# First loads of a hybrid decoder layer on Trainium2: one issuing queue, or two

## The chip, the cores and the metric

The kernel runs on the 8 cores of one Trainium2 chip, each core with its own copy of the weights and its own eighth of the tokens. The metric is the device time in microseconds of the slowest core. No core waits for another, but all of them read from memory at the same moments.

## What is computed

One decoder layer: a pre-RMSNorm, one combined input projection, two attention mixers (banded causal attention with sinks, and a mixture of dilated windows), an output projection, and a squared-ReLU MLP. Cut to what matters at the start:

```python
hn = rms_norm(h, attn_norm_gain[layer])            # x / rms(x) * gain
proj = hn @ w_in[layer]                            # (2048, 1024) @ (1024, 2304)
qa, ka, va, qb, kb, vb = jnp.split(proj, SPLITS, axis=-1)
qa = apply_partial_rope(rms_norm(qa, q_norm_a[layer]), cos, sin)   # cos, sin from positions
...
h = h + mix @ w_out[layer]
h = h + jnp.square(jax.nn.relu(rms_norm(h, gain2) @ w_up)) @ w_down
```

## The kernel before

Every core holds 11 tiles of 128 tokens. A product in float32 is made of three products of rounded parts: both the weights and x are split into a rounded part (`w_hi`, `xT_hi`) and what is left (`w_lo`, `xT_lo`), and a `chunk` multiplies one tile of x with two pieces of `w_in` (128 x 1024 each, 512 KB). The RMSNorm gain is multiplied into the weights; the row factor 1/rms is applied when a product is read out.

The order of the work is written out by hand in `schedule()`: one list of steps, which each engine walks through, doing those steps that are its own. Engines wait for each other by semaphores, so what stands earlier in the list of an engine holds up what stands behind it. The list begins:

- `angles` (VectorE, L887 to L902): from the positions, the angles for rope, a chain of 15 small instructions;
- `rope` (ScalarE, L674, L675): sine and cosine; then `tables`, the second load of an activation table (L679);
- `weigh` 0 and 1 (GpSimd, L814): the gain into the second halves (REST, columns 512 to 1023) of pieces 0 and 1;
- `scale` 0 and 1 (VectorE, L908): the gain into their first halves (FIRST, columns 0 to 511);
- `begin` 0 and 1 (ScalarE L683, VectorE L913): the first halves split into `w_hi` and `w_lo`;
- `turn_x` (0, 0): TensorE transposes the first half of x tile 0 (L1098, four blocks), ScalarE rounds it (L727), VectorE subtracts (L956);
- `warm`: 12 transposes of the identity that keep TensorE busy (L1234); ahead of everything it does 54 of them (L1091);
- `chunk` (0, 0): the first half of the first product (L1139 to L1141), which needs both `begin` pieces and `turn_x` (0, 0);
- then `piece` 0 and 1 (L693, L920: the second halves split), the second half of tile 0, more `warm`, the first half of x tile 1, and `chunk` (0, 1).

So three loads of 256 KB are needed for the first product: FIRST of `w_in` piece 0, FIRST of piece 1, and FIRST of x tile 0. Below they are called w0F, w1F and x0F, and the second halves w0R, w1R and x0R.

Before the change SP (SyncE) issues every load: positions, gains, then w0F, w1F, x0F, w0R, w1R, x0R, then x tiles 1 and 2, piece 2, x tiles 3 and 4, and further pieces as their buffers come free. ScalarE issues none.

Of the kernel before, what the change touches and what calls it, by code (L numbers as in the profile page):

```python
# [96 lines left out]
def wait(eng, sem, count):  # L97

    if count > 0:
        eng.wait_ge(sem, count)  # L100
# [14 lines left out]
def items(u, group):  # L115
    first = ITEMS * u + 4 * (group == "b")
    return list(range(first, first + 4))
# [7 lines left out]
def score_pieces(gi):  # L125

    _, group, _, g = item(gi)
    if group == "a":
        return [[(0, g + 1), (2 + g, 2)]]
    return [[(5 + 3 * g, 3), (g, 1)], [(1, 4)] if g == 0 else [(0, 1), (2, 3)]]  # L130
# [218 lines left out]
def split_phase(nc, x, x_columns, positions, attn_gain, w_in, w_out, mlp_gain, w_up, w_down, head_consts, own_mask,  # L349
# [8 lines left out]
    FIRST, REST = slice(0, D // 2), slice(D // 2, D)  # L358
# [3 lines left out]
    with ExitStack() as ctx:  # L362
        def sb(name, shape, dt=F32):
            return ctx.enter_context(nc.sbuf_tensor(name, shape, dt))

        def sem(name):
            return ctx.enter_context(nc.semaphore(name))
# [4 lines left out]
        stage = sb("w_stage", [P, STAGES_1, D])  # L372
# [24 lines left out]
        pos = sb("pos", [P, TILES], I32)  # L397
# [3 lines left out]
        attn_gains = sb("attn_gains", [P, KT])  # L401
# [21 lines left out]
        pos_landed, freqs_set, gain_landed, const_landed = sem("pos_landed"), sem("freqs_set"), sem("gain_landed"), sem("const_landed")  # L423
# [5 lines left out]
        w_landed = [sem(f"w_landed{b}") for b in range(STAGES_1)]  # L429
        w_hi_done, w_lo_done = sem("w_hi_done"), sem("w_lo_done")  # L430
        x_begun, w_begun = sem("x_begun"), [sem(f"w_begun{w}") for w in range(2)]
# [49 lines left out]
        def x_tile(*load):  # L481
            return x_ring[X_LOADS.index(load) % X_RING]
# [9 lines left out]
        def summed(eng, j):  # L492

            if j in SUMMED_DVE:
                eng.wait_ge(x_sumsq_dve, SUMMED_DVE.index(j) + 1)
            else:
                eng.wait_ge(x_sumsq, SUMMED_ACT.index(j) + 1)
# [23 lines left out]
        def source(w):  # L521
            if w < IN_PIECES:
                return w_in[w]
            if w < IN_PIECES + OUT_PIECES:
                return w_out[w - IN_PIECES]
            kind, f = mlp_pieces[w - IN_PIECES - OUT_PIECES]
            return w_up[f] if kind == "up" else w_down[f]

        def pairs(n, b):

            kind, _, t0, nt = GROUPS[n]
            return [raw_slot(kind, t0 + t) + 2 * b for t in range(nt)]

        def qk_parts(n, b):


            kind, _, t0, nt = GROUPS[n]
            own = (slice(0, HD), slice(HD, P))
            out = []
            for e in range(2):  # L540
                if kind == "q":

                    hi, lo = (qT[:, 2 * b + e, part, :] for part in range(2))
                    if b == 1:
                        hi, lo = (r.rearrange("p (h t q) -> p h t q", h=2, t=Q_TILES) for r in (hi, lo))
                    out.append((own[e], [hi[own[e]], hi[own[1 - e]]], [lo[own[e]], lo[own[1 - e]]]))
                else:
                    keys = (kT_b if kind == "k_b" else kT_a)[:, e, t0 * P:(t0 + nt) * P]
                    out.append((own[e], [keys[own[e], :]], [keys[own[1 - e], :]]))
            return out  # L550
# [41 lines left out]
        def neg_mask(gi, k):  # L592

            _, group, _, g = item(gi)
            if group == "a":
                first = P * len(KEYS_A[0]) * g
                return a_rows[:, first:first + P * len(KEYS_A[g])]
            return own_rows[:] if k == 0 else near[:, BANK * g:BANK * (g + 1)]
# [12 lines left out]
        @block.sync  # L611
        def _(sp):
            def load_x(*load):
                n = X_LOADS.index(load)
                if n >= X_RING:
                    kind, j = X_LOADS[n - X_RING]
                    if kind == "rows":
                        summed(sp, j)
                    else:
                        sp.wait_ge(x_lo_done, j - TURNED + 1)  # L620
                    if j < TURNED:
                        sp.wait_ge(t_done, use["turn_x", j, 1] + 1)
                kind, j = load
                sp.dma_start(x_tile(*load), x[j] if kind == "rows" else x_columns[j - TURNED]) \
                    .then_inc(x_landed[n % X_RING], 16)

            def load_w(w):

                wait(sp, w_lo_done, w - STAGES_1 + 1)
                sp.dma_start(stage[:, w % STAGES_1, :], source(w)).then_inc(w_landed[w % STAGES_1], 16)  # L630

            sp.dma_start(pos[:], positions).then_inc(pos_landed, 16)

            sp.dma_start(attn_gains[:], attn_gain).then_inc(gain_landed, 16)
            for cols, x_sem, w_sems in ((FIRST, x_begun, w_begun), (REST, x_landed[0], w_landed)):
                for w in range(2):
                    sp.dma_start(stage[:, w, cols], w_in[w][:, cols]).then_inc(w_sems[w], 16)
                sp.dma_start(x_tile("rows", 0)[:, cols], x[0][:, cols]).then_inc(x_sem, 16)
            load_x("rows", 1)
            load_x("rows", 2)  # L640
            load_w(2)
            load_x("rows", 3)
            load_x("rows", 4)
            load_w(3)
            load_w(4)
            load_x("columns", 5)
            sp.dma_start(head_rows[:], head_consts.to_broadcast([P, 4 * HD + HEADS_A])).then_inc(const_landed, 16)
            load_x("rows", 5)
            load_w(5)
            for j in range(6, TILES):  # L650
                load_x("columns", j)
                load_x("rows", j)
            sp.dma_start(near[:], near_mask.bitcast(BF16)).then_inc(masks_landed, 16)
            sp.dma_start(a_rows[:], a_mask.bitcast(BF16)).then_inc(masks_landed, 16)
            sp.dma_start(own_rows[:], own_mask).then_inc(masks_landed, 16)
            for w in range(6, PIECES_1):
                if w == PIECES_1 - 2:

                    sp.wait_ge(t_done, use["turn_qk", GROUP_AT["k_b", UNITS - 1, 8], 0] + 1)
                    for t in range(Q_TILES):  # L660
                        sp.dma_start(h[:, t, :], x[t]).then_inc(own_landed, 16)

                    last = items(UNITS - 1, "a")[-1]
                    sp.wait_ge(s_done, scores_before[last] + len(score_pieces(last)))
                    sp.dma_start(mlp_gain_row, mlp_gain.to_broadcast([P, D])).then_inc(own_landed, 16)
                load_w(w)

        @block.scalar
        def _(act):
            nc.scalar.preload_act_table_set("trig_and_small")  # L670

            def rope():
# [882 lines left out]
```

## Time and profile before

| | |
|---|---|
| median of 3 runs | 507.96 us (507.24 to 508.88) |
| profiled execution | 508.7 us; span of its slowest core (core 1) 506.9 us |
| spans of the 8 cores | 503.2 to 506.9 us |
| TensorE busy | 490.9 us of the span of core 1, 97% |
| ScalarE / VectorE / GpSimd busy | 49% / 60% / 25% |
| DMA over the span | 60.23 MB, mean 119 GB/s |

The page shows one execution on the slowest core. It gives busy time by engine, the span in 40 slices, DMA queues, the chain of work that ended last, and the costliest groups of instructions. The trace can also be asked for a stretch in order of time on any core, for the issue and landing of a load, and for each engine's busy time and the granted TensorE clock in a stretch.

### The profile page before, as it was taken

The numbers are of one execution on the slowest core, as the hardware profiler recorded it, in microseconds if no ns is written. First come the engines' busy times: TensorE is split into PE (matmuls) and PEld (weight loads), VectorE is DVE, ScalarE is ACT, GpSimd is POOL, SyncE is SP. The second block draws the span as 40 slices with busy tenths as digits, with TensorE's granted clock in tenths as the row PEclk, the third lists the DMA queues.
The fourth block names the chain that finished last, engine by engine and source line by source line (L and its number), as shares of the span: only waits on it lengthen the run. The fifth ranks groups of instructions, "written<-read, shape, count | busy, mean of one in ns | idle before, by whom it ended". The sixth has DMA issues, their size and how long they took to land. (4 is left out here: it accounts for less than half of the span.)

```text
span 506.9 us, 9483 instructions; the slowest of 8 cores (503.2 to 506.9 us)
## 1 busy us (share of the span) xinstructions
PE 490.9 (97%) x3619; PEld 464.8 (92%) x3619; DVE 305.6 (60%) x591; ACT 246.9 (49%) x464; POOL 129.1 (25%) x280
## 2 busy tenths in 40 slices
PE   7999799999999999999999999999999999999996
PEld 6999799999999999998998888999989998899885
DVE  4468757777349664587677556355555555555553
ACT  3565843645335633547454352544454445454540
POOL 1375865563435450335405000000000000000000
PEclk9899979999999999999999999999999999999999
DMA  6953922211003010032220410465655566555622
GB/s 140 304 168 146 293 103 84 84 44 43 0 2 125 2 43 2 1 124 85 84 85 2 150 59 1 163 211 172 203 183 189 173 200 194 179 175 180 193 81 83
DMA packets 17757, 60.23 MB, mean 119 GB/s; under 512 B 2224, under 2 KB 2480, under 8 KB 17712
## 3 DMA queue, kind: packets, MB, share of 16 engines
q1 hardware_dynamic: 17712, 59.63, 36.3%
q8 instruction: 29, 0.48, 0.4%
q14 instruction: 16, 0.13, 0.1%
HBM read 58.57 MB, written 1.05 MB: 118 GB/s over the span
## 5 line engine op out<-in xcount | busy, mean ns | idle before, releaser
L1139 PE MATMUL proj_ps<-w_hi,xT_hi 128*128 128x256 f32 x456 | 134.6, 295 | 1.3 <-DVE v_a L978 0.7
L1141 PE MATMUL proj_ps<-w_hi,xT_lo 128*128 128x256 f32 x456 | 130.0, 285 | 0.0
L1140 PE MATMUL proj_ps<-w_lo,xT_hi 128*128 128x256 f32 x456 | 130.0, 285 | 0.0
L1358 DVE TENSOR_TENSOR w_lo<-w_stage,w_hi 128x1024 fp32r<-128x1024 f32 x60 | 73.5, 1225 | 31.5 <-ACT w_hi L1335 31.5
L1139 PEld LDWEIGHTS proj_ps<-w_hi,xT_hi 128*128 128x128 f32 x456 | 88.5, 194 | 2.4 <-issue 1.1
L1140 PEld LDWEIGHTS proj_ps<-w_lo,xT_hi 128*128 128x128 f32 x456 | 88.5, 194 | 0.1
L1141 PEld LDWEIGHTS proj_ps<-w_hi,xT_lo 128*128 128x128 f32 x456 | 88.3, 194 | 0.0
L1335 ACT ACTIVATE w_hi<-w_stage 128x1024 fp32r<-128x1024 f32 x60 | 63.2, 1053 | 30.4 <-PE s_ps L1407 29.4
L1256 PE MATMUL up_ps<-xT_hi,w_hi 128*128 128x256 f32 (+1 forms) x272 | 76.6, 282 | 0.5 <-PEq L362 0.3
L1258 PE MATMUL up_ps<-xT_hi,w_lo 128*128 128x256 f32 (+1 forms) x272 | 76.5, 281 | 0.0
L1257 PE MATMUL up_ps<-xT_lo,w_hi 128*128 128x256 f32 (+1 forms) x272 | 76.5, 281 | 0.0
L1256 PEld LDWEIGHTS up_ps<-xT_hi,w_hi 128*128 128x128 f32 x272 | 51.8, 191 | 2.3 <-issue 1.0
L1257 PEld LDWEIGHTS up_ps<-xT_lo,w_hi 128*128 128x128 f32 x272 | 51.8, 190 | 1.2
L1258 PEld LDWEIGHTS up_ps<-xT_hi,w_lo 128*128 128x128 f32 x272 | 51.9, 191 | 0.0
L744 ACT ACTIVATE own_rows<-proj_ps,x_inv 128x128 f32<-128x128 f32 (+1 forms) x57 | 21.7, 381 | 45.0 <-PE proj_ps L1141 44.6
L1345 ACT ACTIVATE relu<-up_ps 128x256 f32<-128x256 f32 x32 | 12.3, 385 | 57.0 <-PE up_ps L1258 57.0
L1367 DVE CAST hidden_hi<-hidden 128x256 fp32r<-128x256 f32 x32 | 9.4, 294 | 49.8 <-ACT hidden L1347 49.8
L814 POOL TENSOR_TENSOR w_stage<-w_stage,attn_gains 128x1024 f32<-128x1024 f32 (+1 forms) x18 | 33.2, 1860 | 16.9 <-DMA w_stage<-w_in_in 16.9
L1098 PE MATMUL t_ps<-ident,probs 128*128 128x128 f32 x216 | 32.8, 275 | 1.9 <-DMA probs<-x_in 1.9
L920 DVE TENSOR_TENSOR w_lo<-w_stage,w_hi 128x1024 fp32r<-128x1024 f32 (+1 forms) x22 | 28.3, 1298 | 10.2 <-ACT w_hi L693 9.9
L774 ACT ACTIVATE probs<-probs,neg_max 128x1024 f32<-128x1024 f32 (+2 forms) x32 | 28.9, 905 | 7.7 <-DVE neg_max L1044 7.7
L843 POOL TENSOR_TENSOR g_tmp<-g_root 128x8 f32<-128x8 f32 (+2 forms) x18 | 4.7, 259 | 109.6 <-ACT g_root L753 105.0
(143 smaller groups left out, 920.3 us busy)
## 6 DMA issues: line engine op xcount, KB each, us to landing
w_stage<-w_up_in SPq DMA_DIRECT2D x32, 512.0 KB, 3.8
w_stage<-w_down_in SPq DMA_DIRECT2D x32, 512.0 KB, 4.7
w_stage<-w_in_in SPq DMA_DIRECT2D x16, 512.0 KB, 4.7
w_stage<-w_out_in SPq DMA_DIRECT2D x8, 512.0 KB, 3.3
probs<-x_in SPq DMA_DIRECT2D x6, 512.0 KB, 7.8
mix<-x_in SPq DMA_DIRECT2D x4, 512.0 KB, 11.1
w_stage<-w_in_in SPq DMA_DIRECT2D x4, 256.0 KB, 7.2
v_b<-x_columns_in SPq DMA_DIRECT2D x2, 512.0 KB, 7.9
```

Of the source, the lines that this page charges most:

```text
L774: nc.scalar.activation(row, row, ACT.Exp, scale=-1.0, bias=neg_max[:, gi % PROBS, last:last + 1], accum_out=den[:, gi % DENS:gi % DENS + 1 ...
L814: nc.gpsimd.tensor_tensor(blocks, blocks, by, ALU.mult).then_inc(w_scaled, 1)
L920: nc.vector.tensor_tensor(lo[:, cols], stage[:, w % STAGES_1, cols], hi[:, cols].bitcast(F32), ALU.subtract) \
L1098: ins = nc.tensor.transpose(t_ps[:, tu % 2, k, :], rows[:, (first + k) * P:(first + k + 1) * P], ident[:])
L1139: nc.tensor.matmul(out, xT_hi[:, t, k, :], hi[:, :, k, :], start=(k == 0), stop=False)
L1140: nc.tensor.matmul(out, xT_hi[:, t, k, :], lo[:, :, k, :], start=False, stop=False)
L1141: ins = nc.tensor.matmul(out, xT_lo[:, t, k, :], hi[:, :, k, :], start=False, stop=(k == KT - 1))
L1256: nc.tensor.matmul(out, w_hi[:, k, :], rows_hi[:, :, k, :], start=(k == 0), stop=False)
L1257: nc.tensor.matmul(out, w_hi[:, k, :], rows_lo[:, :, k, :], start=False, stop=False)
L1258: ins = nc.tensor.matmul(out, w_lo[:, k, :], rows_hi[:, :, k, :], start=False, stop=(k == KT - 1))
L1335: nc.scalar.activation(w_hi[:, (IN_PIECES + n) % SLOTS, :], stage[:, k % STAGES_2, :], ACT.Copy) \
L1358: nc.vector.tensor_tensor(w_lo[:, slot, :], stage[:, k % STAGES_2, :], w_hi[:, slot, :].bitcast(F32), ALU.subtract).then_inc(w_lo_done, 1)
```

## The change

ScalarE issues, ahead of its first table load, the two small loads and both halves of `w_in` piece 0. SP issues x0F, w1F, x0R, w1R, in this order, and then x tile 1 and the rest as before. Destinations, semaphores and all compute stay as they are.

```diff
-            sp.dma_start(pos[:], positions).then_inc(pos_landed, 16)
-
-            sp.dma_start(attn_gains[:], attn_gain).then_inc(gain_landed, 16)
             for cols, x_sem, w_sems in ((FIRST, x_begun, w_begun), (REST, x_landed[0], w_landed)):
-                for w in range(2):
-                    sp.dma_start(stage[:, w, cols], w_in[w][:, cols]).then_inc(w_sems[w], 16)
                 sp.dma_start(x_tile("rows", 0)[:, cols], x[0][:, cols]).then_inc(x_sem, 16)
+                sp.dma_start(stage[:, 1, cols], w_in[1][:, cols]).then_inc(w_sems[1], 16)
             load_x("rows", 1)
...
         @block.scalar
         def _(act):
+            act.dma_start(pos[:], positions).then_inc(pos_landed, 16)
+            act.dma_start(attn_gains[:], attn_gain).then_inc(gain_landed, 16)
+            for cols, w_sems in ((FIRST, w_begun), (REST, w_landed)):
+                act.dma_start(stage[:, 0, cols], w_in[0][:, cols]).then_inc(w_sems[0], 16)
             nc.scalar.preload_act_table_set("trig_and_small")
```

## Rows read from the trace of the kernel before

**Rows 1.** The page: busy time of the engines, share of the span, instructions.
```profile
PE 490.9 (97%) x3619; PEld 464.8 (92%) x3619; DVE 305.6 (60%) x591; ACT 246.9 (49%) x464; POOL 129.1 (25%) x280
```

**Rows 2.** Spans of cores, with the mean granted TensorE clock.
```profile
core 0: 503.8 us, clock 0.995
core 1: 506.9 us, clock 0.990
...
core 4: 505.3 us, clock 0.993
core 5: 504.9 us, clock 0.993
```

**Rows 3.** Core 1 in order of time: start, duration, what, idle before and releaser.
```profile
1.77 0.38 SPq L632 DMA_DIRECT2D pos<-positions_in  x1
...
2.67 0.89 SPq L637 DMA_DIRECT2D w_stage<-w_in_in  x2
...
5.02 1.54 SPq L638 DMA_DIRECT2D probs<-x_in  x1
...
7.32 0.28 ACT L674 ACTIVATE sin<-sin 128x88 f32<-128x88 f32 x1 [4.28 <-DVE cos L902]
...
7.78 1.28 ACT L679 ACT_TABLE_LOAD   x1
...
9.08 0.63 ACT L683 ACTIVATE w_hi<-w_stage 128x512 fp32r<-128x512 f32 x1
...
9.60 0.69 DVE L908 TENSOR_TENSOR w_stage<-w_stage,attn_gains 128x512 f32<-128x512 f32 x1 [0.71 <-DMA w_stage<-w_in_in]
...
11.44 0.66 PE L1098 MATMUL t_ps<-ident,probs 128*128 128x128 f32 x4 [1.94 <-DMA probs<-x_in]
...
11.94 2.73 PE L1234 MATMUL up_ps<-ident 128*128 128x128 f32 x12
...
14.32 0.56 PE L1139 MATMUL proj_ps<-w_hi,xT_hi 128*128 128x256 f32 x1
```

**Rows 4.** Core 0, the same view around its first product.
```profile
10.95 0.66 PE L1098 MATMUL t_ps<-ident,probs 128*128 128x128 f32 x4 [0.27 <-DMA probs<-x_in]
...
11.44 1.47 PE L1234 MATMUL up_ps<-ident 128*128 128x128 f32 x12
...
13.11 0.36 PE L1139 MATMUL proj_ps<-w_hi,xT_hi 128*128 128x256 f32 x1 [0.20 <-DVE xT_lo L956]
```

**Rows 5.** Core 5, the same view.
```profile
9.74 1.29 DVE L913 TENSOR_TENSOR w_lo<-w_stage,w_hi 128x512 fp32r<-128x512 f32 x2 [1.25 <-ACT w_hi L683]
...
11.03 0.69 DVE L956 TENSOR_TENSOR xT_lo<-t_ps,xT_hi 128x512 fp32r<-128x512 f32 x1
...
11.87 0.35 PE L1139 MATMUL proj_ps<-w_hi,xT_hi 128*128 128x256 f32 x1 [0.20 <-DVE xT_lo L956]
```

**Rows 6.** Core 7, the same view: VectorE's subtractions with GpSimd at work beside them.
```profile
9.81 2.14 DVE L913 TENSOR_TENSOR w_lo<-w_stage,w_hi 128x512 fp32r<-128x512 f32 x2 [1.26 <-ACT w_hi L683]
...
12.70 0.36 PE L1139 MATMUL proj_ps<-w_hi,xT_hi 128*128 128x256 f32 x1 [1.66 <-DVE xT_lo L956]
```

**Rows 7.** Core 1, stretches: busy time of each engine, granted clock, DMA share, GB/s.
```profile
4.00:6.00 2.00, 2.00 (x15) 2.00 (x14) 1.72 (x9) 0.00 (x0) 0.00 (x0) 1.00 0.82 82
6.00:8.00 2.00, 2.00 (x21) 2.00 (x19) 1.15 (x5) 0.66 (x3) 0.00 (x0) 1.00 0.72 127
8.00:10.00 2.00, 1.51 (x14) 1.26 (x12) 1.09 (x2) 1.70 (x2) 0.00 (x0) 1.00 1.05 178
...
12.00:14.00 2.00, 2.00 (x11) 2.00 (x10) 0.90 (x2) 1.23 (x2) 1.94 (x2) 0.50 1.08 362
```

**Rows 8.** Core 1, DMA issues: the loads of w0F, positions; x0F, w0R: us to landing.
```profile
w_stage<-w_in_in SPq DMA_DIRECT2D x1, 256.0 KB, 5.5
...
pos<-positions_in SPq DMA_DIRECT2D x1, 5.5 KB, 1.6
...
probs<-x_in SPq DMA_DIRECT2D x1, 256.0 KB, 7.8
...
w_stage<-w_in_in SPq DMA_DIRECT2D x1, 256.0 KB, 7.9
```

**Rows 9.** Core 5, DMA issue at 4.08 us (w0R): us to landing.
```profile
w_stage<-w_in_in SPq DMA_DIRECT2D x1, 256.0 KB, 7.3
```

**Rows 10.** Transposes of x tile 3, cores 1, 5: ns min/median/max, first and last start.
```profile
L1098 PE MATMUL t_ps<-ident,mix x16: 272/272/273, 26.9 to 32.1; 128*128 128x128 f32 x16
...
L1098 PE MATMUL t_ps<-ident,mix x16: 272/272/273, 23.9 to 29.1; 128*128 128x128 f32 x16
```

## The prediction, made before the changed kernel was run

> **What bounds the kernel now.** I read the page first. TensorE is busy for 97% of the span [rows 1], so what counts is when it begins its first product and where it falls idle afterwards. The change touches nothing behind the first microseconds, so I then read the spans of the cores, and after that the first 15 us of several cores in order of time. The reader is to see three things there.
>
> First, the slowest core is an outlier. Core 1 ends at 506.9 us; cores 4 and 5, the next of these rows, at 505.3 and 504.9 [rows 2]. The profiled run took 508.7 us, which is 1.8 us over the span of core 1 and 0.74 us over the median of the runs.
>
> Second, the moment of the first product (L1139) differs by core: 14.32 us on core 1, 13.11 on core 0, 12.70 on core 7, 11.87 on core 5 [rows 3 to 6]. On core 5 no load sets it. ScalarE rounds from 9.08 us on, since it must first make sine and cosine and load a table [rows 3]; VectorE then subtracts twice and a third time for x, and the product follows 0.20 us later [rows 5]. That is the floor: about 11.9 us, 2.8 us behind 9.08. On cores 0 and 1 x0F is late. On core 1 it lands at 11.4 us (issued at 3.61, 7.8 to land [rows 8]), TensorE has been idle for 1.94 us, its granted clock then stands at 0.50 of full speed, which is the lower of its two levels, between 12 and 14 us [rows 7], and the 12 keep-warm transposes take 2.73 us [rows 3] where core 0 needs 1.47 [rows 4].
>
> Third, what lies behind the first product is a fixed length. The first transpose of x tile 3 comes 12.0 us behind it on core 5 and 12.6 on core 1 (26.9 - 14.3, some of it at the lower clock), and from there to the end core 5 needs 481.0 us, core 1 480.0 [rows 2, 3, 5, 10]. A later start is not made good; an earlier start than 11.9 us isn't to be had by loads.
>
> **The change part by part.**
>
> *Issue time.* SP issues a load every 0.45 us (two in 0.89 [rows 3]). Before, w0F is third, at 2.67 us, and x0F fifth, at 3.61. After, x0F leaves first at 1.77, w1F at 2.2, x0R and w1R at 2.7 and 3.1; ScalarE, which starts its list at the same 1.77, issues positions, gains, w0F at 2.67 and w0R at 3.1. So the first large load starts 0.90 us earlier, and all six are out by 3.6 us instead of 5.5. The trace has no load issued by ScalarE. I take SP's 0.38 to 0.45 us for each; the upper bound is SP's own slow issue of 1.54 [rows 3], which over four issues is 6.2 us. The cover is ScalarE's idle time of 4.28 us ahead of the sine [rows 3], less the first table load, which now follows the issues: with 0.45 each they end at 3.6, the table load at 4.9, and 2.4 us of cover stay. With 1.54 each everything behind moves by 1.9 us. I take nothing for it, since the slow issue of SP is its eighth and ScalarE makes only four.
>
> *Bandwidth.* Between 4 and 10 us core 1 moves 82 to 178 GB/s with its DMA engines 0.72 to 1.05 busy, and later, at a share of 1.08, 362 [rows 7]. So in this stretch they are hardly idle while they deliver little, with eight cores asking at once, and a queue waits in front of them: the six loads land one after the other. I therefore take it that the bytes come at the same rate as before, shifted by the 0.90 us. The other end, that two queues fill the idle share (0.28 between 6 and 8 us) and more, is the first rival.
>
> The rule of the Trainium skill is of the same side (DMA: Bandwidth & Descriptors, section "Issuing engines are not separate DMA queues"): loads from either engine run on the same 16 engines and interleave, and a second issuer only saves the time of issuing. By it, too, the rate stays; the page adds that each engine takes turns between the queues by packets (section "Queues, rings and completion order"). No row of this trace has two large queues side by side.
>
> *Order.* Before, the three needed loads are the first three of one queue. After, x0F and w1F are ahead on SP's queue while w0F and w0R share the engines with them. If the two take turns, w1F is complete only when about four loads of 256 KB have been delivered. The fourth of before (w0R) landed at 4.08 + 7.9 = 12.0 us on core 1 and 4.08 + 7.3 = 11.4 on core 5 [rows 8, 9]; less 0.90 that is 11.1 and 10.5 for w1F. Bounds: the second of before less 0.9 (9.60 - 0.9 = 8.7 on core 1 [rows 3]), and the fourth without any shift, 12.0.
>
> *What is queued behind it.* This is the expensive part. x0F stood last in the chain: transposes, rounding, one subtraction. w1F stands before it on VectorE: `scale` 1 waits for it, and behind that wait are `begin` 0, `begin` 1 and the subtraction for x. Four operations of 0.69 us and 0.20 make 2.96 us from its landing to the product [rows 3 to 5], where x0F needs 2.2 (10.95 to 13.11 on core 0 [rows 4]). w0R lands nearly together with w1F, so GpSimd multiplies beside VectorE: on core 7 the two subtractions took 2.14 us instead of core 5's 1.29 [rows 5, 6]. Between 0 and 0.85 us for that; I take 0.4.
>
> *Positions.* They now share the engines with x0F from the first packet on. Their landing (3.4 us on core 1 [rows 3, 8]) starts a chain that reaches the first rounding at 9.08 and the product at 11.9 at the earliest, 8.5 us later. Not earlier than before; at the latest when x0F is through, which by w0F's 5.5 us is 1.77 + 5.5 = 7.3, so 0 to 3.9 us later. In the forecast I take 1 us, as the small load can go in between; the product could then start at 12.9, hidden behind w1F.
>
> *Sum.* Core 1: 11.1 + 2.96 + 0.4 = 14.5 us for the first product, 0.2 later than now. x0F is early, so TensorE transposes directly after its warm-up, keeps warm, and then is idle for 2 to 3 us until w1F's chain is through; as 1.94 us of idle had the clock fall on core 1, I count the 12.6 of core 1 again, not 12.0. 14.5 + 12.6 + 480.0 = 507.1 us of span. Core 5: 10.5 + 2.96 + 0.4 = 13.9; + 12.0 + 481.0 = 506.9, two microseconds more than now. So the outlier stays about where it is and others join it; with eight cores near each other I take 507.2 for the slowest. Plus 1.8 this is 509.0 for the profiled run, 0.3 more than before. Against the median it is + 0.3 if the median moves as the profiled run does (508.3), and + 1.0 if late cores become the rule (509.0). I take 508.7.
>
> **The rivals.**
>
> *A. The loads come in time.* If the two queues together draw more than one did, or the small loads get through at once, w1F and w0F land by 9 us on all cores and the start is at the floor, 11.9 to 12.7 (the latter with GpSimd beside, as on core 7). The slowest core is then one like 4 or 5, at 505.3, and with the 1.8 the time is 507.1. For it: single cores drew much more than 178 GB/s later on, and the share of 0.72 leaves room. Against it: the low rate at a share near 1. Even so the gain is bounded to some 1.6 us of the profiled run, as cores that were never late end at 505 us.
>
> *B. Positions come late (the slower side).* If the engines take turns between the queues, each small packet of the positions waits for a 2 KB row of x0F. If they land over 2.1 us later (5.6 us plus 8.5 is the 14.1 that w1F gives), they set the start on every core: at 3.3 us later, 15.2. With 0.4 for GpSimd, TensorE idle for over 3 us and the clock down, 15.2 + 0.4 + 12.6 + 480.0 to 481.0 = 508.2 to 509.2 of span, 510.0 to 511.0 of time, 510.4 in the middle. For it: w0F took 5.5 us, so early packets are slow. Against it: alone they needed only 1.6 us from issue to landing [rows 8], and nothing else is under way at that moment.
>
> *C. The change doesn't do what it says.* If the engines served both queues strictly in the order of issue, w0F would come third at core 1's 11.4 - 0.9 = 10.5 us, with one more operation behind it (3.65 us), and the start would be 14.2: the forecast again. It has no time of its own.
>
> **How the numbers follow.** Forecast, with C: 0.47, 508.7 us, by its bounds 507.6 to 509.9 (w1F half a microsecond either way, 0 to 0.85 for GpSimd, clock down or not). A: 0.32, 507.1, 506.3 to 507.8. B: 0.20, 509.6 to 511. Something else, 0.01. A measurement of this kernel can tell about 0.3% (1.5 us) from no change: below 506.4 is faster, above 509.5 slower. Below 506.4 lies the lower tail of A (0.09) and the rest: 0.10. Above 509.5 lies B and the upper fifth of the forecast: 0.29. In between 0.61. The range, 506.6 to 510.6, leaves out the tail of A and the upper third of B.
>
> **What would show it.** In the changed kernel's trace: x0F and w0F land early, and `scale` 1 (the second L908) is released by the load of piece 1 at 10 to 11 us on the cores that were late; the first L1139 stands at 13.5 to 14.5 on most cores, released by L956; TensorE idles ahead of it, not ahead of L1098. Under A the second L908 follows the first at once and L1139 is at 11.9 to 12.7 on all cores. Under B the first L891 starts at 5.5 us or later and ScalarE's sine and first L683 move with it. The forecast is wrong if L908 waits for nothing, if L891 moves by over 2 us, or if the length from L1139 to the end isn't the 492 to 493 us of now.

## The result: slower by 0.9%, and the profile after

| | before | after |
|---|---|---|
| median | 508.42 us (507.24 to 509.44, 4 runs) | 512.84 us (512.04 to 514.07, 4 runs) |
| ratio | | 1.0090, 95% interval 1.0059 to 1.0121 |
| profiled execution | 508.7 us, span 506.9 | 512.92 us, span 511.1 |
| slowest core of the profile | core 1 | core 0 |

The change cost 4.4 us where I had forecast 508.7 and a range up to 510.6. In the experiments below a few executions fell into a slower state, 4% longer and more; ratios leave them out, medians don't. The spans of the changed kernel, with the mean granted clock, against [rows 2]:

```profile
core 0: 511.1 us, clock 0.990
core 1: 507.9 us, clock 0.993
core 2: 507.8 us, clock 0.993
core 3: 505.1 us, clock 0.993
core 4: 509.1 us, clock 0.987
core 5: 504.4 us, clock 0.996
core 6: 508.1 us, clock 0.989
core 7: 508.4 us, clock 0.992
```

Before, one core stood out above 505.3 us. Now six of eight do. The page of the changed kernel says where TensorE waits: its first product's line now has 8.1 us of idle time ahead of it, 6.8 of them ended by L956, VectorE's subtraction for x.

```profile
PE 490.7 (96%) x3619; PEld 464.7 (91%) x3619; DVE 307.8 (60%) x591; ACT 246.6 (48%) x464; POOL 128.9 (25%) x280
...
L1139 PE MATMUL proj_ps<-w_hi,xT_hi 128*128 128x256 f32 x456 | 134.7, 295 | 8.1 <-DVE xT_lo L956 6.8
```

TensorE is busy for the same 491 us as in [rows 1], so between the slowest cores of the two profiles the difference is waiting. Core 0 in order of time (start, duration, what, idle before and releaser), to be held against [rows 3] and [rows 4]:

```profile
1.76 0.42 ACTq L666 DMA_DIRECT2D pos<-positions_in  x1
1.77 0.37 SPq L633 DMA_DIRECT2D probs<-x_in  x1
...
2.69 0.94 ACTq L669 DMA_DIRECT2D w_stage<-w_in_in  x2
...
5.04 0.17 DVE L891 CAST posf<-pos 128x11 f32<-128x11 int32 x1 [5.04 <-DMA pos<-positions_in]
...
8.97 0.28 ACT L674 ACTIVATE sin<-sin 128x88 f32<-128x88 f32 x1 [4.03 <-DVE cos L902]
...
13.20 1.29 DVE L908 TENSOR_TENSOR w_stage<-w_stage,attn_gains 128x512 f32<-128x512 f32 x2 [4.27 <-DMA w_stage<-w_in_in]
...
14.58 2.48 POOL L814 TENSOR_TENSOR w_stage<-w_stage,attn_gains 128x512 f32<-128x512 f32 x2 [12.48 <-DMA w_stage<-w_in_in]
14.59 3.02 DVE L913 TENSOR_TENSOR w_lo<-w_stage,w_hi 128x512 fp32r<-128x512 f32 x2
...
17.53 0.68 DVE L956 TENSOR_TENSOR xT_lo<-t_ps,xT_hi 128x512 fp32r<-128x512 f32 x1
...
18.36 0.55 PE L1139 MATMUL proj_ps<-w_hi,xT_hi 128*128 128x256 f32 x1 [6.79 <-DVE xT_lo L956]
```

Read it from below. The first product is at 18.36 us, 5.25 later than the same core's 13.11 of before [rows 4]. Behind it both of VectorE's scalings (L908, x2, back to back) had waited for a load. Both started with it, so it was w0F, the first in the list, that was late; w1F was there. The two subtractions took 3.02 us beside GpSimd's 2.48, where core 5 of before needed 1.29 [rows 5]. Positions were taken up at 5.04 instead of 3.4 us, and the sine moved from 7.3 to 8.97 with them. And the clock: in the four microseconds from 18 us on it stood at 0.50, the lower level. Below are stretches of core 0 with the columns of [rows 7]: those four microseconds, then from the first product to x tile 3 in the changed kernel, and the same piece of work in the kernel before.

```profile
18.00:22.00 4.00, 3.64 (x17) 3.67 (x18) 1.41 (x3) 0.00 (x0) 0.00 (x0) 0.50 0.78 213
18.36:32.50 14.14, 14.14 (x105) 14.14 (x106) 6.16 (x11) 6.82 (x16) 4.44 (x10) 0.84 0.59 182
13.11:25.20 12.09, 12.09 (x105) 12.09 (x106) 6.66 (x11) 7.65 (x18) 4.97 (x11) 1.00 1.01 314
```

The account of core 0 closes: the transposes of x tile 3 begin at 32.5 us, 14.1 behind the product where it was 12.1 before, and from there to the end it is 478.6 us, as before (503.8 - 25.2). So 5.25 us come from the later product and 2.0 from the clock, together the 7.3 by which this core is slower. That the 2.0 are the clock can be read from the last two stretches: TensorE does the same 105 matmuls without a gap, in 14.14 us at a mean clock of 0.84 and in 12.09 at 1.00.

```profile
L1098 PE MATMUL t_ps<-ident,mix x16: 272/273/273, 32.5 to 37.7; 128*128 128x128 f32 x16
```

Where the loads went is in the issues of core 0 (columns as in [rows 8]: KB, us from issue to landing). Shown are the positions (ScalarE) beside x0F (SP), both issued at 1.8 us; the gains, issued at 2.21; and w0F, issued at 2.69.

```profile
probs<-x_in SPq DMA_DIRECT2D x1, 256.0 KB, 3.1
pos<-positions_in ACTq DMA_DIRECT2D x1, 5.5 KB, 3.3
...
attn_gains<-attn_gain_in ACTq DMA_DIRECT2D x1, 4.0 KB, 6.7
w_stage<-w_in_in ACTq DMA_DIRECT2D x1, 256.0 KB, 10.5
```

Loads land in pairs on all eight cores: the first of each queue together (x0F at 4.9, positions at 5.1 us), then the second of each (w1F at 8.8, gains at 8.9), then the third (x0R, w0F). The two of a pair are within 0.9 us of each other, but for core 0's third, with 1.8. A load of 4 KB takes as long as the one of 256 KB beside it. The packets say why. Core 1, all packets between 3.0 and 4.5 us, by queue (q1 is SP's, q10 ScalarE's):

```profile
DMA packets 427, 0.43 MB, mean 286 GB/s; under 512 B 221, under 2 KB 221, under 8 KB 427
...
q1 hardware_dynamic: 226, 0.42, 83.9%
q10 hardware_dynamic: 201, 0.01, 8.5%
```

226 packets of one queue and 201 of the other, with 0.42 MB against 0.01. Before, positions and gains were alone and went through in one microsecond (core 1, 2.5 to 3.5 us):

```profile
DMA packets 283, 0.01 MB, mean 10 GB/s; under 512 B 283, under 2 KB 283, under 8 KB 283
```

So the engines took turns between the two queues one packet, that is one row, at a time, whatever its size: each small row was held up by one of 2 KB. The Trainium skill says that an engine goes round between queues by packets, and that a packet is typically some 9 to 17 descriptors (DMA: Bandwidth & Descriptors, section "Queues, rings and completion order"). By these counts the trace agrees with the going round, but not with that size of a turn, and the counts decide here. They are of one core and 1.5 us; that it holds beyond them is what the experiments are for.

### The profile page after: what moved, and what is told of

The parts are those of the page before. It is cut to its first block and busy times, and to the rows that moved or that the text cites. A ratio compares the mean times of both kernels' runs of the same rounds, so it can differ in the third digit from the quotient of the medians.

```text
span 511.1 us, 9483 instructions; the slowest of 8 cores (504.4 to 511.1 us)
## 1 busy us (share of the span) xinstructions
PE 490.7 (96%) x3619; PEld 464.7 (91%) x3619; DVE 307.8 (60%) x591; ACT 246.6 (48%) x464; POOL 128.9 (25%) x280
## 5 line engine op out<-in xcount | busy, mean ns | idle before, releaser
L1345 ACT ACTIVATE relu<-up_ps 128x256 f32<-128x256 f32 x32 | 12.3, 384 | 57.0 <-PE up_ps L1258 57.0
L1192 PEld LDWEIGHTS up_ps<-v_b,probsT 128*128 128x128 f32 x256 | 31.8, 192 | 0.4
```

Source lines behind the costliest of these rows:

```text
L1192: ins = nc.tensor.matmul(o_ps[:, gi % 2, 0:HD], pT[:, p_slot[gi, k], b * P:(b + 1) * P], v, start=(k + b == 0), stop=(k == len(groups) - 1 ...
```

## The experiments

Theory T, formed from this: turns by packet, so that the k-th load of one queue lands with the k-th of the other. Rivals: S, loads issued by ScalarE are slow in themselves; O, only the order of arrival counts. Three kernels (e1, e2, e4) move loads between the queues, e3 keeps one queue but takes the changed kernel's order, e5 puts the loads in a better pairing, e6 and e7 treat the costs behind the landing, and e8 and e9 look for a faster kernel. The lists of loads are short for the code that issues them.

| kernel | median, us | before beside it | ratio (95% interval) |
|---|---|---|---|
| e1_small_on_act | 513.34 | 507.68 | 1.0102 (1.0078 to 1.0126) |
| e2_small_on_sp | 510.92 | 507.68 | 1.0060 (1.0041 to 1.0079) |
| e3_one_queue | 512.28 | 507.68 | 1.0080 (1.0057 to 1.0102) |
| e4_one_small_each | 511.50 | 507.68 | 1.0061 (1.0042 to 1.0079) |
| e5_pair_first | 508.55 | 508.91 | 0.9997 (0.9982 to 1.0011) |
| e6_gpsimd_waits | 511.07 | 508.91 | 1.0044 (1.0026 to 1.0061) |
| e7_keep_warm | 511.65 | 508.91 | 1.0046 (1.0024 to 1.0068) |
| e8_before_gpsimd_waits | 507.74 | 508.36 | 1.0001 (0.9984 to 1.0018) |
| e9_pair_gpsimd_waits | 507.93 | 508.36 | 1.0003 (0.9988 to 1.0017) |

Ratios, not medians, compare across groups, since each group had its own runs of the kernel before. The changed kernel was not run again beside them, so its 1.0090 is held against theirs through the kernel before alone. And each kernel has one profile: where a load lands differs from execution to execution, so the landing times below are those of that one execution.

**e1: only the two small loads move to ScalarE.**

```diff
-SP:  pos gains w0F w1F x0F w0R w1R x0R
+SP:  w0F w1F x0F w0R w1R x0R
+ACT: pos gains
```

> ScalarE issues only the two small loads; SP issues the six halves in the order of the kernel before (w0F, w1F, x0F, w0R, w1R, x0R), 0.9 us earlier. Theory T (the DMA engines take turns between the two queues packet by packet, whatever the packet's size, so that a small load of one queue lands with the large one of the same place in the other): the positions land with w0F at 4.5 to 5.6 us instead of 3.4, the gains with w1F; the first product can't start before positions + 8.5 us = 13.1 us on any core; time 508 to 510, about as before. Rival S (loads issued by ScalarE land late in themselves, whatever SP has in flight): the positions are late too, but w0F is no earlier than before less 0.9 on the slow cores (7.3 us) and does not land together with them. Rival O (only the order of the halves counts): positions at 3.4 us, product at 11.9 on good cores, time 506.5 to 507.5.

Core 0, in order of time:

```profile
8.80 0.17 DVE L892 CAST posf<-pos 128x11 f32<-128x11 int32 x1 [8.80 <-DMA pos<-positions_in]
...
11.67 2.15 POOL L815 TENSOR_TENSOR w_stage<-w_stage,attn_gains 128x512 f32<-128x512 f32 x2 [9.57 <-DMA w_stage<-w_in_in]
11.96 0.93 DVE L901 TENSOR_SCALAR squares<-sin 128x88 f32<-128x88 f32 x1
12.92 1.01 DVE L902 TENSOR_TENSOR squares<-squares,sin 128x88 f32<-128x88 f32 x1
...
14.09 1.29 DVE L909 TENSOR_TENSOR w_stage<-w_stage,attn_gains 128x512 f32<-128x512 f32 x2
14.20 0.28 ACT L675 ACTIVATE sin<-sin 128x88 f32<-128x88 f32 x1 [10.23 <-DVE cos L903]
...
18.66 0.55 PE L1140 MATMUL proj_ps<-w_hi,xT_hi 128*128 128x256 f32 x1 [5.53 <-DVE xT_lo L957]
```

The large loads keep their good order and start 0.9 us earlier, and by its median it is the slowest of all. Positions landed 0.1 to 1.4 us behind w0F on every core, four of them at 4.9 to 5.4 us and four at 7.9 to 8.8: 9.5 KB of small loads, moved beside the right ones. L909 waits for no load; it stands behind the angles. From L892 to the sine these took 5.4 us instead of the 3.9 of before (3.40 to 7.32 on core 1), with GpSimd at its scalings beside them: L901 and L902 took 0.93 and 1.01 us, where the same two took 0.21 and 0.25 on core 1 of before. The product came 8.9 to 9.9 us behind the positions on all cores, at 14.2 to 18.7 us. O falls, as nothing in the order of the large loads had changed. T's place was right, but its size wasn't: I had written 508 to 510 us and positions at 5.6 at the latest. The slow first load takes the small one with it to 8.8.

**e2: the small loads stay on SP, w0F and w0R go to ScalarE.**

```diff
-SP:  pos gains w0F w1F x0F w0R w1R x0R
+SP:  pos gains x0F w1F x0R w1R
+ACT: w0F w0R
```

> SP issues positions, gains, x0F, w1F, x0R, w1R; ScalarE issues only w0F and w0R. T: now SP's positions are the late ones (4.5 to 5.6 us, together with ScalarE's w0F), the gains land with w0R, x0F third and w1F fourth of the large ones at 9.5 to 11 us; first product at 14.5 to 16 us on the late cores, time 510 to 512. S: positions at 3.4 us as ever, w0F late. O: like T in the time, with positions at 3.4 us.

The two loads issued first on core 6:

```profile
w_stage<-w_in_in ACTq DMA_DIRECT2D x1, 256.0 KB, 4.4
pos<-positions_in SPq DMA_DIRECT2D x1, 5.5 KB, 4.1
```

Now it is SP's small load that is late (4.6 to 5.9 us on the eight cores), and ScalarE's w0F is early (4.9 to 6.2). S falls with that: it was not the issuing engine that made a load late, but what stood in the other queue. The product was at 13.9 to 15.3 us, at 9.2 to 10 us behind the positions, since GpSimd worked beside the angles again.

**e3: one queue, the changed kernel's order of arrival.**

```diff
-SP:  pos gains w0F w1F x0F w0R w1R x0R
+SP:  pos gains x0F w1F x0R w0F w1R w0R
```

> SP issues everything, in the order in which the loads of the changed kernel land: positions, gains, x0F, w1F, x0R, w0F, w1R, w0R. This is the changed kernel's order of arrival without a second queue. T: positions at 3.4 us; w0F is the fourth large load of one queue and lands at 10.5 to 12 us on the late cores, the product comes 3.7 to 5.2 us behind it, at 14.5 to 17 us; time 511 to 513, close to the changed kernel: the order of arrival is what costs, the second queue is only how it came about. S and every theory by which two queues side by side are slow in themselves: below 510.

Core 1:

```profile
3.54 0.17 DVE L892 CAST posf<-pos 128x11 f32<-128x11 int32 x1 [3.54 <-DMA pos<-positions_in]
...
11.66 1.29 DVE L909 TENSOR_TENSOR w_stage<-w_stage,attn_gains 128x512 f32<-128x512 f32 x2 [4.22 <-DMA w_stage<-w_in_in]
13.00 2.49 POOL L815 TENSOR_TENSOR w_stage<-w_stage,attn_gains 128x512 f32<-128x512 f32 x2 [10.90 <-DMA w_stage<-w_in_in]
13.05 2.98 DVE L914 TENSOR_TENSOR w_lo<-w_stage,w_hi 128x512 fp32r<-128x512 f32 x2
...
16.78 0.55 PE L1140 MATMUL proj_ps<-w_hi,xT_hi 128*128 128x256 f32 x1 [5.64 <-DVE xT_lo L957]
```

The ratio is that of the changed kernel within the intervals, without a second queue: its order of arrival alone, w0F last of the needed loads, can cost as much. Positions were at 3.4 to 3.6 us as before. On cores 0 and 4, where w0F landed at 8.6 us, the product was at 12.1 and 12.5; on the six others at 15.8 to 16.8. So O is right in part: in e1 the right order with late positions cost 1.0%, here the wrong order with early positions 0.8%. The changed kernel has both faults and costs 0.9%. That they don't add up fits with a product that waits for the later of two chains, as it does in the profiles.

**e4: one small load on each queue.**

```diff
-SP:  pos gains w0F w1F x0F w0R w1R x0R
+SP:  pos x0F w1F x0R w1R
+ACT: gains w0F w0R
```

> SP issues positions, x0F, w1F, x0R, w1R; ScalarE issues gains, w0F, w0R: each queue begins with one small load, so no small one stands beside a large one. T: positions and gains both land at 3.4 to 3.6 us; w0F lands with x0F as the second large load, w1F with w0R as the fourth; the second L908 (w1F), not the first, waits longest; product at w1F + 3 + 0 to 1.7 us for GpSimd, 12 to 15 us; time 509 to 511, one to three microseconds under the changed kernel. S: w0F lands as late as in the changed kernel (8 to 13 us), time 512 to 513.

Core 0:

```profile
9.43 0.69 DVE L909 TENSOR_TENSOR w_stage<-w_stage,attn_gains 128x512 f32<-128x512 f32 x1 [1.92 <-DMA w_stage<-w_in_in]
...
12.04 0.69 DVE L909 TENSOR_TENSOR w_stage<-w_stage,attn_gains 128x512 f32<-128x512 f32 x1 [1.92 <-DMA w_stage<-w_in_in]
12.37 2.71 POOL L815 TENSOR_TENSOR w_stage<-w_stage,attn_gains 128x512 f32<-128x512 f32 x2 [10.27 <-DMA w_stage<-w_in_in]
12.65 2.97 DVE L914 TENSOR_TENSOR w_lo<-w_stage,w_hi 128x512 fp32r<-128x512 f32 x2
```

Small beside small costs nothing: positions were at 3.4 to 4.0 us on all cores. The pairs move up by one: x0F with w0F (8.3 and 9.4 us here), w1F with w0R (12.1 and 12.3). This is the arrangement that my forecast had assumed for the changed kernel, the second scaling released by w1F with w0R beside it, and it costs 0.6%, at 511.50 us a little more than the 509 to 511 that I had expected. On core 0 the product came at 16.37 us, 4.3 behind w1F, and x tile 3 at 29.8, 13.4 behind the product.

**e5: the changed idea in the pairing that T asks for.**

```diff
-SP:  pos gains w0F w1F x0F w0R w1R x0R
+SP:  pos w0F x0F w0R w1R x0R
+ACT: gains w1F
```

> SP issues positions, w0F, x0F, w0R, w1R, x0R; ScalarE issues gains and w1F only. T (turns): the small loads stand beside each other and land at 3.4 to 3.8 us; w0F and w1F land together as the first two large loads, at 6 to 9 us; x0F is third as before, issued 0.9 us earlier with the first transfer 0.45 us earlier; so the first product at 11.9 to 13.5 us, the time 506.8 to 508, within 0.2% of the kernel before, perhaps 0.5 us better. Against it: if a second queue costs something beyond the turns, 509 or more.

w0F and w1F land together (6.6 to 9.3 and 6.9 to 10.1 us), the small loads at 3.5 to 4.4, x0F behind them, and the product is at 12.4 to 14.2 us. The ratio is 0.9997. So a second queue of ScalarE costs nothing in itself that these runs could measure, and issuing the needed loads 0.5 to 0.9 us earlier brings nothing that they could measure either.

**e6: the changed kernel, GpSimd waits until VectorE's second subtraction is done.** This tells what the work side by side costs.

```diff
     def scale_piece(w):   # on GpSimd
+        if w < 2: pool.wait_ge(w_lo_begun, 2)
```

> The changed kernel, but GpSimd multiplies the second halves of pieces 0 and 1 only after VectorE has split both first halves. Theory: on the late cores the two subtractions (L913) take 1.3 us instead of 2.1 to 3.0 and the product comes 3.7 us after w0F's landing instead of 5.1; time 511 to 512, 0.8 to 1.6 us under the changed kernel's 512.8. Rival: the second halves are then late and the second half of the first product waits for them, time as the changed kernel.

Core 5, where the loads set the start:

```profile
11.50 1.29 DVE L910 TENSOR_TENSOR w_stage<-w_stage,attn_gains 128x512 f32<-128x512 f32 x2 [2.51 <-DMA w_stage<-w_in_in]
...
12.89 1.30 DVE L915 TENSOR_TENSOR w_lo<-w_stage,w_hi 128x512 fp32r<-128x512 f32 x2
...
14.93 0.36 PE L1141 MATMUL proj_ps<-w_hi,xT_hi 128*128 128x256 f32 x1 [2.64 <-DVE xT_lo L958]
```

The subtractions took 1.29 to 1.30 us on all eight cores, and where w0F was last, the product followed 3.4 to 3.5 us behind it instead of 4.3 to 5.2. The ratio is 1.0044 where the changed kernel had 1.0090: by the middles 0.5% of 508 us, 2.3 us, though the intervals overlap by a hair. More than the 0.85 to 1.7 us of the subtractions themselves; the clock that falls with a longer idle is one candidate for the rest, the start of other runs another, and I can't divide it. What is left is late loads. On core 3 these are the positions:

```profile
9.25 0.17 DVE L893 CAST posf<-pos 128x11 f32<-128x11 int32 x1 [9.25 <-DMA pos<-positions_in]
...
17.63 0.55 PE L1141 MATMUL proj_ps<-w_hi,xT_hi 128*128 128x256 f32 x1 [5.82 <-DVE xT_lo L958]
```

9.25 us, 5.9 later than before and in step with x0F (9.07), with the product 8.4 us behind. That is my rival B, at a size that I hadn't allowed it. Cores 0 and 4 show it too (7.92 and 8.23 to products at 16.30 and 16.61).

**e7: the changed kernel, TensorE kept at work ahead of the first product.** The 30 additional transposes fill its idle time.

```diff
-        for _ in range(KEEP_WARM):
+        warmed.append(1)      # 1 at the first call only
+        for _ in range(KEEP_WARM + (30 if len(warmed) == 1 else 0)):
```

> The changed kernel, with 42 instead of 12 keep-warm transposes ahead of the first product, 3.7 us more of TensorE work at the full clock. Theory (TensorE's idle time before the late first product costs a second time, through the granted clock): no stretch at 0.50 behind the first product on cores whose product is at 15 to 16 us, from the first product to x tile 3 12.0 us instead of 13.3 to 14.7; the product itself not before 15.3 us on any core; time 511 to 512. Rival: clock not touched by it or the delay eats it, 513 to 514.

Stretches of core 7 (length, then busy time of TensorE, its weight load, VectorE, ScalarE, GpSimd; granted clock, DMA share, GB/s), first of the changed kernel:

```profile
12.00:16.00 4.00, 0.87 (x5) 0.90 (x6) 3.76 (x6) 2.56 (x5) 2.76 (x2) 0.93 1.01 326
16.00:20.00 4.00, 4.00 (x26) 4.00 (x25) 0.67 (x1) 0.00 (x0) 0.00 (x0) 0.64 1.01 288
```

and of e7:

```profile
12.00:16.00 4.00, 3.12 (x29) 2.88 (x27) 3.22 (x3) 2.89 (x6) 2.48 (x2) 1.00 1.02 307
16.00:20.00 4.00, 3.73 (x33) 3.76 (x34) 1.32 (x3) 0.28 (x1) 0.00 (x0) 1.00 0.97 254
```

With TensorE idle for most of four microseconds, the clock of the four behind them is 0.64; with transposes in the gap it stays at 1.00. From the first product to x tile 3 it was 12.0 to 12.1 us on seven cores of e7 and 13.7 on one; on the changed kernel's, in order, 14.1, 13.7, 13.7, 12.1, 14.7, 12.0, 13.7, 13.6. So the fallen clock costs 1.5 to 2.6 us on six cores. The ratio, 1.0046, agrees with that: half of the loss, by the middles, though the intervals overlap. The halves of e6 and e7 are not two separate sums: a shorter wait also keeps the clock up. Two things came out other than expected: the product stood at 14.8 and 15.1 us on cores 0 and 5, earlier than the 15.3 that I had given as the earliest, and on core 2, whose positions landed at 8.4, TensorE still idled for 3.14 us and the clock fell (the 13.7).

**e8 and e9: GpSimd's wait added to the kernel before, and to e5.** Both look for a kernel that beats the one before.

> The kernel before (one queue), with GpSimd held until both first halves are split. Theory: in the kernel before GpSimd stood beside VectorE only on the cores whose w0R came early, which are not the slowest ones; the late cores' start is set by x0F. So the subtractions take 1.3 to 1.5 us on all cores, the slowest core does not gain: within 0.2% of the kernel before (506.9 to 509). Rival: the side-by-side work costs the slowest core too, 0.3% or more faster.

> e5 (w0F and w1F side by side on two queues) with GpSimd held until both first halves are split. In e5 the latest core had its subtractions beside GpSimd (2.95 instead of 1.29 us) and the product at 14.2 us. Theory: that core's product moves to 12.6 to 13.3 us, the slowest is then one with late x0F at 13.8; 0.1 to 0.3% under the kernel before, at best just measurable (506.5 to 508). Rival: equal to e5.

In e8 the subtractions took 1.3 to 1.5 us and the product stood at 11.8 to 12.7 us on all eight cores, without the late ones of [rows 3, 4]. In that execution the slowest core ended at 504.9 us instead of 506.9, and the time was 506.7. But x0F had landed by 7.9 to 10.1 us, where it took until 11.4 on core 1 of before, and GpSimd's wait doesn't touch that load: the profile caught early loads, and over all runs the ratio is 1.0001. In e9 the product was at 12.0 to 14.0, the latest on a core whose x0F came at 11.8; the ratio is 1.0003, so the 0.1 to 0.3% that I had hoped for isn't there. No version beats the kernel before.

## Why the prediction was wrong

Much of the mechanism was right: bandwidth isn't won, the queues take turns, what VectorE has queued behind a late weight is the expensive part, and the clock falls once more. The forecast gave 508.7 us, the kernel took 512.8, outside the range. By the steps:

- *Order* failed, and it is the step whose mechanism was wrong, not only its size. I counted turns in bytes, so that w1F would be complete as the fourth of four loads. By packets each small load holds up its queue for the length of a large one beside it. Two small ones ahead of w0F thus made w0F the late load; w1F, which I had at 11.1 or 10.5 us, landed at 5.7 to 8.8. w0F landed at 7.7 to 13.2, on five of eight cores within the bounds of 8.7 to 12.0 that I had set for w1F. That was luck, and the name of the load matters: behind w0F both scalings are still to do, one operation more. Rival C had priced just that (3.65 us), from another cause, and I had dismissed it as having no time of its own. This step alone doesn't explain the miss: e4 has the arrangement that I had assumed, its 511.50 us lie outside my range too, and the changed kernel is only 0.3% over it by the middles of the ratios, with overlapping intervals. On core 0 of e4 w1F landed 1.0 us later than my 11.1, and the rest was missing in the next steps: a chain of 4.3 us instead of 3.4, and 13.4 to x tile 3 instead of 12.6.
- *GpSimd side by side* was mis-sized. I took 0.4 of a range of 0 to 0.85 us, from one core of before [rows 6]. The two subtractions took 2.1 to 3.0 us against 1.29, that is 0.85 to 1.7 more: from w0F's landing to the product 4.3 us on cores 2 and 7 and 5.0 to 5.2 on cores 0, 1 and 4, instead of 3.65. e6 shows it by its absence: without GpSimd beside it the same chain took 3.4 to 3.5.
- *Positions* were mis-sized, and their bound too. I took 1 us, hidden; in the profile they were 1.3 to 2.2 us later than 3.4, and they set the start of cores 3, 5 and 6 (casts at 4.75, 5.28 and 5.44 us, products at 13.14, 13.66 and 13.83: the 8.4 us that I had read as 8.5). In e6's profile, with the same loads, they were up to 5.9 us later, beyond the 3.9 of my upper bound, since I had taken x0F alone at w0F's speed of before, while in that profile x0F takes 3.1 us on core 1 and 7.3 on core 3. That the small load goes in between fails by the packet counts, 226 against 201. Rival B was the true one for this part, and I gave it 0.20. It isn't the whole: its time was 510.0 to 511.0, and the changed kernel's slowest core waited for w0F. In the profiles of e6 and e7, with the same loads, the slowest core waited for the positions (9.25 and 8.36 us), so which of the two comes last differs from execution to execution.
- *The clock* was mis-sized. I counted 12.6 us from product to x tile 3; six cores took 13.6 to 14.7, 1.0 to 2.1 more. I had taken the price from core 1, idle for 1.94 us, for an idle time that I myself put at 2 to 3 us and that was 3.3 to 6.8 us on the five cores where w0F came last.
- *Issue time* held: ScalarE needed 0.42 to 0.47 us for each load, its table load was done by 4.9 us, and it was idle for 4.03 us ahead of the sine. *Bandwidth* held on the mean of the eight cores, 183 GB/s before and 200 after between 4 and 10 us, but not core by core: core 1 went from 129 to 250, and core 0, the slowest, from 146 to 111. Why wasn't settled, and with it stays open why w0F came as late as 13.2 us on just that core.
- *The fixed tail* held: on core 0 478.6 us from x tile 3 to the end in both.
- *The sum* of core 0, step by step with what was measured: 13.2 for w0F + 5.16 for the chain + 14.1 + 478.6 = 511.1 us. Mine for core 1 was 11.1 + 3.36 + 12.6 + 480.0 = 507.1. So the landing is 2.1 us over my sum, the chain 1.8, the clock 1.5, and the tail 1.4 under it.

The range failed for a reason of its own. I had made late weights and late positions alternatives, each with the mild values of the other costs. They share one cause, the turns by packet, and come together. On the five cores where w0F came last GpSimd's cost and the clock came with them; on core 6, late by its positions, the clock alone. And it takes only one core of eight: cores 3 and 5 still ended at 504.4 to 505.1 us.

## What to carry to other kernels

In this kernel nothing was to be had by dividing the loads that are needed first: in the best pairing (e5) the second queue saved 0.5 to 0.9 us of issue time and nothing that could be measured of the whole, and in the others it cost 0.6 to 1.0%. One queue in the order of need is the safe choice. If loads are divided, count them off in pairs: the k-th of one queue lands with the k-th of the other where both have as many rows (128 here, of 2 KB or of some ten bytes; in the changed kernel at most 1.8 us apart), so that a small load that starts a long chain must not stand beside a large one, and no small load may stand ahead of the large one that is needed first. Price a late load with all that is queued behind the waiting instruction, with what other engines then do beside it, with the clock that an idle TensorE loses, and on the slowest core, not on the usual one. And compare medians of several runs before you credit a change with an earlier start: one profile may have caught early loads, as e8's did.

## What was unexpected in the hardware

- A load of 4.0 KB took 6.7 us beside one of 256 KB on core 0 (it had gone through with the positions in about one microsecond alone), and positions landed as late as 8.8 us in e1 and 9.25 in e6.
- Work on GpSimd slows VectorE's small operations as well: the chain from L892 to the sine in e1 took 5.4 us instead of 3.9, and a pair of 128x512 subtractions up to 3.02 instead of 1.29.
- A start that differs by a few microseconds between the cores is not made good anywhere behind it: from x tile 3 to the end the cores of both profiles need 478.5 to 481.0 us, however late they began.
